# Fusing the norm's row factor into the residual add at the four sub-layer boundaries of a two-layer trunk

## The chip, the cores and the metric

One core of one Trainium2 chip. The metric is the device time of one execution in microseconds; the kernel before has a median of 1366.38 us over three runs (1365.93 to 1366.7).

## What is computed

A trunk of two layers on x of 512 rows by 1024 columns (float32). Layer 0 mixes tokens by retention, layer 1 by differential attention, and each is followed by a SwiGLU FFN, so that there are four sub-layers:

```
def rmsnorm(x, g):
    y = xf * lax.rsqrt(jnp.mean(xf * xf, axis=-1, keepdims=True) + RMS_EPS)
    return y * g
...
for i in range(DEPTH):
    x = x + rmsnorm(mixer(rmsnorm(x, g[0])), g[1])
    x = x + rmsnorm(swiglu(rmsnorm(x, g[2])), g[3])
```

The change touches only the outer norm with its add, `x + rmsnorm(f, g)`. For a row of f it is x + f * r * g: r is one number for each row (the factor 1/sqrt(mean square + eps)), g is one number for each column (the norm's weights).

## The kernel before, in words

The 512 rows are four row tiles t = 0 to 3 of 128 rows, which sit on the partitions. Every product is done as three matmuls of a high and a low part of both sides (L1474 to L1476), so that each weight and each activation is first split: ScalarE writes the high part, VectorE the low part by a subtraction (`low`, L1022).

The four sub-layers end in a "closing" c = 0 to 3 (retention's output product, FFN, attention's output product, FFN), whose result f lies in PSUM: row tile t has banks 2t and 2t+1, 128x1024 float32. TensorE works through the last pieces in the order of `LAST_ROWS`, so the row tiles finish one after another. Between closing c and the first products of the next sub-layer lies a **boundary**. There, for each row tile:

- ScalarE squares f and sums (`post_square`, L698, its instructions at L681); this raises `post_ssq`.
- GpSimd makes the factor r, an add of eps (L595) and a power of -0.5 (L597) on 128x1 (`post`, L603); this raises `post_rstd`.
- VectorE waits for the factor and writes f * r * g to a place of `tmp` (`post_scale`, L1050, instruction L1058), then adds this to x (`post_add`, L1062, L1071; the very last row tile in two halves, L1068). This raises `x_added`.
- The next norm: ScalarE squares x (`pre_square`, L683), GpSimd makes its factor (`pre`, L599), VectorE writes x * r * g_pre to `tmp` (`pre_scale`, L1032, L1042), TensorE turns it by eight transposes into PSUM (`turn_rows`, L1514, L1520), ScalarE takes the high part (`pre_high`, L693) and VectorE the low part (`pre_low`, L1045).

Every engine has its order of work written out by hand in its own `boundary(c)`. VectorE's is at L1073: scale and add for row tile 0, the same for 1, `pre_scale` 0 and 1, a weight's low part, `pre_low` 0, scale 2, `pre_low` 1, add 2, half of another weight's low part, scale 3, add 3, `pre_scale` 2 and 3, `pre_low` 2 and 3. Of that other weight GpSimd makes the first half (L621), between its factors `post(c, 2)` and `pre(c + 1, 2)`; `post(c, 3)` and `pre(c + 1, 3)` come last (L607 to L625). `tmp` has three places; `POST_PLACE` and `pre_place` (L1851, L1854) say which row tile uses which.

TensorE's order: `last_rows` (L1557) puts the turn of row tile 0 before piece (2, 2) and of row tile 1 before piece (1, 3) of the closing. `after_closing` (L1575) then computes the first products of the next sub-layer, first for row tiles 0 and 1 (half 0), with the turns of row tiles 2 and 3 after its third column tile, then for row tiles 2 and 3 (half 1), which waits for the low parts of both (`h_split`). At boundary 2 TensorE's order is its own: the turn of row tile 0 stands in the last `last_rows` call, L1843.

SyncE loads the next `g_post` once `post_scaled` says that the last one was read (L502), and stores x at the end as `x_added` rises (L577 to L583).

Of the kernel before, what the change touches and what calls it, by code (L numbers as in the profile page):

```python
# [10 lines left out]
ALU = mybir.AluOpType  # L11
# [4 lines left out]
D = 1024  # L16
ST = S // P
# [81 lines left out]
def build(nc, A, out):  # L99
# [3 lines left out]
    with ExitStack() as ctx:  # L103
        def sb(name, shape, dt=F32, within=ctx):
            return within.enter_context(nc.sbuf_tensor(name, shape, dt))

        def sem(name):
            return ctx.enter_context(nc.semaphore(name))


        x = sb("x", [P, ST, D])
# [8 lines left out]
        tmp = sb("tmp", [P, 3, D])  # L120
# [3 lines left out]
        rstd = sb("rstd", [P, 16])  # L124
# [11 lines left out]
        g_post = sb("g_post", [P, D])  # L136
# [45 lines left out]
        def bank(b, n=1):  # L182
            return ps[:, b * BANK:(b + n) * BANK]
# [45 lines left out]
        post_ssq = sem("post_ssq")  # L229
        post_ms = sem("post_ms")  # L230
        post_rstd = sem("post_rstd")
        post_scaled = sem("post_scaled")
        x_added = sem("x_added")
        pre_ssq = sem("pre_ssq")
        pre_ms = sem("pre_ms")
# [103 lines left out]
        def spread(src, n):  # L339

            return bass.AP(tensor=src.tensor, offset=src.offset, ap=[[0, P], [1, n]])
# [7 lines left out]
        def weight_parts(slot):  # L349
            return (w_hi[slot][:], w_lo[slot][:]) if slot < 2 else (spare_hi[:], spare_lo[:])  # L350
# [73 lines left out]
        def last_slots(c):  # L424

            a, b = (CLOSERS[c][0] + CLOSERS[c][1] - 1) % 2, (CLOSERS[c][0] + CLOSERS[c][1]) % 2
            return (b, 2, a, b) if c == 1 else (2, b, a, 2)

        def closing_steps(c, step, eng):

            n = CLOSERS[c][1]
            pairs = (n - 4) // 2
            step(0, 0)
            if pairs:
                with eng.Fori(0, pairs) as i:
                    for j in (1, 2):
                        step(2 * i + j, j)
            for i in range(1 + 2 * pairs, n - 3):
                step(i, i)
# [5 lines left out]
        def _(sp):  # L445
            def load(u, slot, src):
                sp.wait_ge(w_split, u - 1 + PRIME)
                k, n = src.shape[1], src.shape[2]
                dst = raw[slot][:, 0:k * n].rearrange("p (k n) -> p k n", k=k)
                sp.dma_start(dst, src).then_inc(raw_in[slot], 16)  # L450
# [35 lines left out]
            def closing(c):  # L486
                u0, n = CLOSERS[c]

                def step(i, par):
                    load(u0 + i, (u0 + par) % 2, close_w[c][:, bass.ds(2 * i, 2), :])  # L490

                if c % 2:
                    sp.wait_ge(t_made, SUMS.at(c // 2, FFN_N - 1, "T3"))
                    sp.wait_ge(form_split, LOWS.at(c // 2, FFN_N - 1, "B11"))
                load(u0, u0 % 2, close_w[c][:, 0:2, :])
                if c % 2:
                    sp.wait_ge(form_split, LOWS.at(c // 2, FFN_N - 1, "T4"))

                gain = A["norm_gains"][c // 2]
                sp.wait_ge(pre_scaled, ST * (c + 1))  # L500
                if c:
                    sp.wait_ge(post_scaled, ST * c)  # L502
                else:
                    sp.wait_ge(qk_split, 2 * RET_HEADS)
                sp.dma_start(g_post[:], spread(gain[2 * (c % 2) + 1], D)).then_inc(gpost_in, 16)
                if c < 3:
                    nxt = A["norm_gains"][(c + 1) // 2][2 * ((c + 1) % 2)]
                    sp.dma_start(g_pre[:], spread(nxt, D)).then_inc(gpre_in, 16)

                def but_first(i, par):  # L510
                    if not (isinstance(i, int) and i == 0):
                        step(i, par)

                closing_steps(c, but_first, sp)
                for i in range(n - 3, n):
                    step(i, i)
# [36 lines left out]
            def bias_tile(head, j):  # L553
                src = bias_tiles[bass.ds(head, 1)].rearrange("a p s -> (a p) s")
                sp.dma_start(nbias[j][:], src).then_inc(nbias_in[j], 16)

            closing(0)
            gate_up(0)
            closing(1)

            sp.wait_ge(hid1_made, seventh(0, FFN_N - 1))
# [18 lines left out]
            for half in range(2):  # L580
                cols = slice(half * D // 2, (half + 1) * D // 2)
# [432 lines left out]
        def _(dve):  # L1014
# [7 lines left out]
            def low(out_ap, whole, high, done):  # L1022

                nc.vector.tensor_tensor(out_ap, whole, high.bitcast(F32), ALU.subtract).then_inc(done, 1)  # L1024

            def prep(u, slot, place=None):

                high, rest = weight_parts(slot if place is None else place)
                dve.wait_ge(w_hi_made, u + 1)
                low(rest, raw[slot][:], high, w_split)  # L1030

            def pre_scale(c, t):  # L1032
                dve.wait_ge(pre_rstd, ST * c + t + 1)
                if t == 0:
                    dve.wait_ge(gpre_in, 16 * (c + 1))
                if c == 0 and t >= 1:
                    dve.wait_ge(pre_turned, t)
                if c and t == 1:
                    dve.wait_ge(x_added, ST * (c - 1) + 1)
                if c and t == 2:  # L1040
                    dve.wait_ge(pre_turned, ST * c + 1)
                nc.vector.scalar_tensor_tensor(out=tmp[:, pre_place(c, t), :], in0=x[:, t, :], scalar=rstd[:, 4 + t:5 + t],  # L1042
                                               in1=g_pre[:], op0=ALU.mult, op1=ALU.mult).then_inc(pre_scaled, 1)

            def pre_low(c, t):  # L1045
                dve.wait_ge(h_hi_made, ST * c + t + 1)
                low(h_lo[:, :, t * P:(t + 1) * P], turned_rows(c, t),
                    h_hi[:, :, t * P:(t + 1) * P], h_split)

            def post_scale(c, t):  # L1050
                dve.wait_ge(post_rstd, ST * c + t + 1)
                if t == 0:
                    dve.wait_ge(gpost_in, 16 * (c + 1))
                if t >= 2:
                    dve.wait_ge(x_added, ST * c + t)
                if t == 3 and c < 3:
                    dve.wait_ge(pre_turned, ST * (c + 1) + 2)
                nc.vector.scalar_tensor_tensor(out=tmp[:, POST_PLACE[t], :], in0=bank(2 * t, 2),  # L1058
                                               scalar=rstd[:, t:t + 1], in1=g_post[:],
                                               op0=ALU.mult, op1=ALU.mult).then_inc(post_scaled, 1)  # L1060

            def post_add(c, t):  # L1062
                dve.wait_ge(post_scaled, ST * c + t + 1)
                dve.wait_ge(x_added, ST * c + t)
                if (c, t) == (3, ST - 1):

                    for cols in (slice(0, D // 2), slice(D // 2, D)):
                        nc.vector.tensor_tensor(x[:, t, cols], x[:, t, cols], tmp[:, POST_PLACE[t], cols], ALU.add)\  # L1068
                            .then_inc(x_added, 1)
                    return  # L1070
                nc.vector.tensor_tensor(x[:, t, :], x[:, t, :], tmp[:, POST_PLACE[t], :], ALU.add).then_inc(x_added, 1)  # L1071

            def boundary(c):  # L1073
                for t in range(2 if c < 3 else ST):
                    post_scale(c, t)
                    post_add(c, t)
                if c == 3:
                    return
                nxt = CLOSERS[c][0] + CLOSERS[c][1]
                slots = last_slots(c)  # L1080
                pre_scale(c + 1, 0)
                pre_scale(c + 1, 1)
                prep(nxt, nxt % 2, slots[2])
                pre_low(c + 1, 0)
                post_scale(c, 2)
                pre_low(c + 1, 1)
                post_add(c, 2)

                dve.wait_ge(w_hi_made, nxt + 2)
                dve.wait_ge(w_pool, c + 1)  # L1090
                high, rest = weight_parts(slots[3])
                low(rest[:, HALF:UNIT], raw[(nxt + 1) % 2][:, HALF:UNIT], high[:, HALF:UNIT], w_split)
                post_scale(c, 3)
                post_add(c, 3)
                pre_scale(c + 1, 2)
                pre_scale(c + 1, 3)
                pre_low(c + 1, 2)
                pre_low(c + 1, 3)
# [179 lines left out]
            for i in range(2):  # L1278
                a, b = lt[:, 128 * i:128 * i + 64], lt[:, 128 * i + 64:128 * i + 128]
                nc.vector.tensor_tensor_reduce(out=junk[:, 64 * i:64 * i + 64],  # L1280
                                               in0=a, in1=b, scale=1.0, scalar=0.0,
                                               op0=ALU.mult, op1=ALU.add, accum_out=lam[:, i:i + 1]).then_inc(lam_sum, 1)
# [568 lines left out]
POST_PLACE = (0, 1, 1, 0)  # L1851
# [58 lines left out]
```

## Time and profile before

| what | value |
|---|---|
| time of the profiled execution | 1366.52 us |
| its span | 1364.7 us |
| median of three runs | 1366.38 us |
| PE busy | 1342.4 us (98%) |
| DVE busy | 806.8 us (59%), 879 instructions |
| ACT busy | 533.4 us (39%) |
| POOL busy | 80.7 us (6%), 129 instructions |
| granted TensorE clock, mean | 0.997 |

The profiled execution's time is its span and 1.8 us around it; it stands 0.14 us above the median. PE is TensorE, DVE VectorE, ACT ScalarE, POOL GpSimd, SP SyncE. A line of the timeline is: start, duration, engine, line, operation, out<-in, shape, and in brackets how long the engine was idle before it and whose end ended that. Where VectorE's instructions follow each other without a wait, the next one's start stands a little ahead of the end of the one before, since they overlap.

### The profile page before, as it was taken

The numbers are of one execution on the slowest core, as the hardware profiler recorded it, in microseconds if no ns is written. First come the engines' busy times: TensorE is split into PE (matmuls) and PEld (weight loads), VectorE is DVE, ScalarE is ACT, GpSimd is POOL, SyncE is SP. The second block draws the span as 40 slices with busy tenths as digits, with TensorE's granted clock in tenths as the row PEclk, the third lists the DMA queues.
The fourth block names the chain that finished last, engine by engine and source line by source line (L and its number), as shares of the span: only waits on it lengthen the run. The fifth ranks groups of instructions, "written<-read, shape, count | busy, mean of one in ns | idle before, by whom it ended". The sixth has DMA issues, their size and how long they took to land.

```text
span 1364.7 us, 19690 instructions
## 1 busy us (share of the span) xinstructions
PE 1342.4 (98%) x8124; PEld 1198.4 (88%) x8124; DVE 806.8 (59%) x879; ACT 533.4 (39%) x670; POOL 80.7 (6%) x129
## 2 busy tenths in 40 slices
PE   7999999999999999999999999999999999999997
PEld 5888888888889899999888898899788999998886
DVE  4634435262357788887333666767568888874342
ACT  4233333233234444443222455456354444443231
POOL 1000000000011000000000211221120000000001
PEclk9999999999999999999999999999999999999999
DMA  6322313341323233323224123223224233323221
GB/s 232 105 83 90 111 61 111 127 151 42 113 93 124 93 94 109 113 89 124 93 92 139 31 70 108 61 86 124 92 81 131 85 109 94 109 63 123 92 93 62
DMA packets 90871, 136.54 MB, mean 100 GB/s; under 512 B 3211, under 2 KB 69003, under 8 KB 90804
## 3 DMA queue, kind: packets, MB, share of 16 engines
q1 hardware_dynamic: 89088, 132.07, 29.8%
q10 hardware_dynamic: 1716, 3.51, 0.7%
q8 instruction: 50, 0.82, 0.3%
q14 instruction: 17, 0.14, 0.0%
HBM read 133.45 MB, written 4.21 MB: 101 GB/s over the span
## 4 chain that ended last, share of the span: by engine, by line
PE 93%; DVE 3%; POOL 1%; ACT 1%; DMA 0%; issue 0%; POOLq 0%; DVEq 0%; SPq 0%; ACTq 0%
PE ps L1474 30%; PE ps L1475 30%; PE ps L1476 30%; PE ps L1740 1%; PE ps L1520 1%; POOL rstd L597 1%; PE ps L1762 1%; PE ps L1761 1%; PE ps L1665 1%; PE ps L1750 0%; DVE tmp L1042 0%; DMA g_pre<-in_norm_gains 0%; DVE tmp L1058 0%; POOL spare_lo L621 0%; ACT junk L681 0%
## 5 line engine op out<-in xcount | busy, mean ns | idle before, releaser
L1024 DVE TENSOR_TENSOR w_lo<-raw,w_hi 128x2048 fp32r<-128x2048 f32 (+1 forms) x81 | 170.4, 2104 | 267.9 <-ACT w_hi L672 247.0
L1474 PE MATMUL ps<-h_hi,w_hi 128*128 128x256 f32 (+1 forms) x704 | 230.8, 328 | 0.0
L1476 PE MATMUL ps<-h_hi,w_lo 128*128 128x256 f32 (+1 forms) x704 | 229.9, 327 | 0.0
L1475 PE MATMUL ps<-h_lo,w_hi 128*128 128x256 f32 (+1 forms) x704 | 229.9, 327 | 0.0
L672 ACT ACTIVATE w_hi<-raw 128x2048 fp32r<-128x2048 f32 x67 | 128.1, 1912 | 208.8 <-PE ps L1476 206.7
L1474 PE MATMUL ps<-w_hi,act_hi 128*128 128x512 f32 x448 | 174.8, 390 | 0.1
L1476 PE MATMUL ps<-w_hi,act_lo 128*128 128x512 f32 x448 | 174.4, 389 | 0.0
L1475 PE MATMUL ps<-w_lo,act_hi 128*128 128x512 f32 x448 | 174.3, 389 | 0.0
L1474 PEld LDWEIGHTS ps<-h_hi,w_hi 128*128 128x128 f32 x704 | 133.9, 190 | 11.5 <-DVE w_lo L1024 0.2
L1476 PEld LDWEIGHTS ps<-h_hi,w_lo 128*128 128x128 f32 x704 | 133.9, 190 | 11.4
L1475 PEld LDWEIGHTS ps<-h_lo,w_hi 128*128 128x128 f32 x704 | 134.0, 190 | 11.0
L1474 PE MATMUL ps<-w_hi,h_hi 128*128 128x512 f32 x256 | 101.0, 395 | 0.0
L1475 PE MATMUL ps<-w_lo,h_hi 128*128 128x512 f32 x256 | 100.4, 392 | 0.0
L1476 PE MATMUL ps<-w_hi,h_lo 128*128 128x512 f32 x256 | 100.2, 391 | 0.0
L1474 PEld LDWEIGHTS ps<-w_hi,act_hi 128*128 128x128 f32 x448 | 84.1, 188 | 17.8 <-issue 0.5
L1476 PEld LDWEIGHTS ps<-w_hi,act_lo 128*128 128x128 f32 x448 | 84.1, 188 | 17.6
L1475 PEld LDWEIGHTS ps<-w_lo,act_hi 128*128 128x128 f32 x448 | 84.1, 188 | 17.1
L769 ACT ACTIVATE w_hi<-w_sum 128x1024 fp32r<-128x1024 f32 x48 | 50.9, 1061 | 121.7 <-DVE w_sum L1157 121.7
L1474 PE MATMUL ps<-act_hi,w_hi 128*128 128x256 f32 x288 | 81.5, 283 | 0.0
L1475 PE MATMUL ps<-act_lo,w_hi 128*128 128x256 f32 x288 | 81.5, 283 | 0.0
L1476 PE MATMUL ps<-act_hi,w_lo 128*128 128x256 f32 x288 | 81.5, 283 | 0.0
L595 POOL TENSOR_TENSOR rstd<-ssq,eps 128x1 f32<-128x1 f32 (+1 forms) x36 | 9.8, 272 | 1106.5 <-ACT junk L681 1106.5
(217 smaller groups left out, 2821.6 us busy)
## 6 DMA issues: line engine op xcount, KB each, us to landing
raw<-in_ret_w_in SPq DMA_DIRECT2D x23, 1024.0 KB, 5.1
raw<-in_ffn_w_down SPq DMA_DIRECT2D x22, 1024.0 KB, 5.0
raw<-in_ffn_w_up SPq DMA_DIRECT2D x24, 512.0 KB, 4.6
raw<-in_ffn_w_gate SPq DMA_DIRECT2D x24, 512.0 KB, 3.9
raw<-in_ret_w_out SPq DMA_DIRECT2D x8, 1024.0 KB, 4.9
raw<-in_diff_w_in SPq DMA_DIRECT2D x8, 1024.0 KB, 5.6
tmp<-in_ffn_w_gate SPq DMA_DIRECT2D x12, 512.0 KB, 4.1
tmp<-in_ffn_w_up SPq DMA_DIRECT2D x12, 512.0 KB, 4.5
```

The lines of the kernel that those rows point to most:

```text
L597: nc.gpsimd.tensor_tensor(out_ap, out_ap, expo[:, 0:cols], ALU.pow).then_inc(done, 1)
L672: nc.scalar.activation(high, raw[slot][:, 0:size], ACT.Copy).then_inc(w_hi_made, 1)
L769: nc.scalar.activation(form(l, f)[0], src, ACT.Copy).then_inc(form_hi_made, 1)
L1024: nc.vector.tensor_tensor(out_ap, whole, high.bitcast(F32), ALU.subtract).then_inc(done, 1)
L1474: nc.tensor.matmul(out_ap, a_hi, b_hi, start=start, stop=False, skip_group_check=shared)
L1475: nc.tensor.matmul(out_ap, a_hi, b_lo, start=False, stop=False, skip_group_check=shared)
L1476: return nc.tensor.matmul(out_ap, a_lo, b_hi, start=False, stop=stop, skip_group_check=shared)
L1520: mm = nc.tensor.transpose(rows[:, k, :], tmp[:, pre_place(c, t), k * P:(k + 1) * P], ident[:])
L1665: mm = nc.tensor.transpose(bank(t)[:, a * P:(a + 1) * P], gated[:, t, a * P:(a + 1) * P], ident[:])
L1740: mm = nc.tensor.matmul(scores(t, i), q, k, start=part == 0, stop=part == 2)
L1761: nc.tensor.matmul(o, aT_hi[:, at], v, start=k == 0, stop=False)
L1762: mm = nc.tensor.matmul(o, aT_lo[:, at], v, start=False, stop=k == t)
```

## The change

VectorE's two instructions for a row tile are cut in another way. `post_gain` multiplies f by the weights g as soon as ScalarE's square is done (`post_ssq`, which rises once the row tile's result is finished and squared) and writes f * g to `tmp`. `post_add` waits for the factor and does x = (f * g) * r + x in one scalar_tensor_tensor; the very last row tile again in two halves. For row tiles 0 and 1 the order becomes gain 0, gain 1, add 0, add 1; for the others gain takes the place of scale. The semaphore `post_scaled` becomes `post_gained`, for SyncE too.

```
-                    sp.wait_ge(post_scaled, ST * c)
+                    sp.wait_ge(post_gained, ST * c)
...
-            def post_scale(c, t):
-                dve.wait_ge(post_rstd, ST * c + t + 1)
+            def post_gain(c, t):
+                dve.wait_ge(post_ssq, ST * c + t + 1)
                 if t == 0:
                     dve.wait_ge(gpost_in, 16 * (c + 1))
                 if t >= 2:
                     dve.wait_ge(x_added, ST * c + t)
                 if t == 3 and c < 3:
                     dve.wait_ge(pre_turned, ST * (c + 1) + 2)
-                nc.vector.scalar_tensor_tensor(out=tmp[:, POST_PLACE[t], :], in0=bank(2 * t, 2),
-                                               scalar=rstd[:, t:t + 1], in1=g_post[:],
-                                               op0=ALU.mult, op1=ALU.mult).then_inc(post_scaled, 1)
+                nc.vector.tensor_tensor(tmp[:, POST_PLACE[t], :], bank(2 * t, 2), g_post[:], ALU.mult).then_inc(post_gained, 1)
 
             def post_add(c, t):
-                dve.wait_ge(post_scaled, ST * c + t + 1)
+                dve.wait_ge(post_gained, ST * c + t + 1)
+                dve.wait_ge(post_rstd, ST * c + t + 1)
                 dve.wait_ge(x_added, ST * c + t)
-                if (c, t) == (3, ST - 1):
-
-                    for cols in (slice(0, D // 2), slice(D // 2, D)):
-                        nc.vector.tensor_tensor(x[:, t, cols], x[:, t, cols], tmp[:, POST_PLACE[t], cols], ALU.add)\
-                            .then_inc(x_added, 1)
-                    return
-                nc.vector.tensor_tensor(x[:, t, :], x[:, t, :], tmp[:, POST_PLACE[t], :], ALU.add).then_inc(x_added, 1)
+                parts = (slice(0, D // 2), slice(D // 2, D)) if (c, t) == (3, ST - 1) else (slice(0, D),)
+                for cols in parts:
+                    nc.vector.scalar_tensor_tensor(out=x[:, t, cols], in0=tmp[:, POST_PLACE[t], cols],
+                                                   scalar=rstd[:, t:t + 1], in1=x[:, t, cols],
+                                                   op0=ALU.mult, op1=ALU.add).then_inc(x_added, 1)
 
             def boundary(c):
-                for t in range(2 if c < 3 else ST):
-                    post_scale(c, t)
-                    post_add(c, t)
+                post_gain(c, 0)
+                post_gain(c, 1)
+                post_add(c, 0)
+                post_add(c, 1)
                 if c == 3:
+                    for t in (2, 3):
+                        post_gain(c, t)
+                        post_add(c, t)
                     return
...
-                post_scale(c, 2)
+                post_gain(c, 2)
...
-                post_scale(c, 3)
+                post_gain(c, 3)
                 post_add(c, 3)
```

## Rows read from the trace of the kernel before

**Rows 1.** The page, section 4: the chain that ended last, shares of the span by engine.

```profile
PE 93%; DVE 3%; POOL 1%; ACT 1%; DMA 0%; issue 0%; POOLq 0%; DVEq 0%; SPq 0%; ACTq 0%
```

**Rows 2.** Waits of PE, whole span: releaser, us in total, times, longest.

```profile
PE ps L1520 <- DVE tmp L1042: 12.4, 5, 8.6
```

**Rows 3.** The chain of waits in order of time, first boundary: start us, us, what.

```profile
409.63 0.87 PE ps L1520 x8
...
416.92 1.93 ACT spare_hi L672
...
421.55 1.51 POOL rstd L597
...
423.30 0.56 POOL rstd L597
...
425.21 1.24 DVE x L1071
...
428.54 1.30 DVE tmp L1042
...
429.89 1.09 PE ps L1520 x8
```

**Rows 4.** Timeline of PE at the turns of rows 2 and 3.

```profile
428.07 1.04 PE L1520 MATMUL ps<-ident,tmp 128*128 128x128 f32 x8
...
430.74 0.36 PE L1474 MATMUL ps<-h_hi,spare_hi 128*128 128x256 f32 x1
...
1019.09 1.09 PE L1520 MATMUL ps<-ident,tmp 128*128 128x128 f32 x8 [0.78 <-DVE tmp L1042]
```

**Rows 5.** VectorE by line and shape: xcount, busy us, mean ns, idle before.

```profile
L1042 DVE SCALAR_TENSOR_TENSOR tmp<-x,rstd,g_pre 128x1024 f32<-128x1024 f32 x16 | 20.5, 1283 | 18.1 <-POOL rstd L597 8.1 <-DMA g_pre<-in_norm_gains 6.3 <-PE ps L1520 3.6
L1024 DVE TENSOR_TENSOR h_lo<-ps,h_hi 128x1024 fp32r<-128x1024 f32 x16 | 19.5, 1220 | 4.5 <-ACT h_hi L695 4.5
...
L1328 DVE SCALAR_TENSOR_TENSOR gated<-ps,rstd,gated 128x512 f32<-128x512 f32 x16 | 12.0, 752 | 41.6 <-ACT gated L891 41.6
```

**Rows 6.** Timelines of VectorE and GpSimd near the kernel's start.

```profile
15.80 1.29 DVE L1042 SCALAR_TENSOR_TENSOR tmp<-x,rstd,g_pre 128x1024 f32<-128x1024 f32 x1 [0.44 <-POOL rstd L597]
17.00 1.22 DVE L1024 TENSOR_TENSOR h_lo<-ps,h_hi 128x1024 fp32r<-128x1024 f32 x1
...
16.16 0.98 POOL L595 TENSOR_TENSOR rstd<-ssq,eps 128x1 f32<-128x1 f32 x1 [0.39 <-ACT junk L681]
17.21 0.55 POOL L597 TENSOR_TENSOR rstd<-rstd,expo 128x1 f32<-128x1 f32 x1
```

**Rows 7.** The square of row tile 1 and the turn of row tile 0, first and third boundary.

```profile
402.42 0.20 ACT L681 ACTIVATION_READ_ACCUMULATOR junk<-ps 128x1 f32 x1
...
409.47 1.04 PE L1520 MATMUL ps<-ident,tmp 128*128 128x128 f32 x8
...
992.99 0.20 ACT L681 ACTIVATION_READ_ACCUMULATOR junk<-ps 128x1 f32 x1
...
998.68 1.03 PE L1520 MATMUL ps<-ident,tmp 128*128 128x128 f32 x8
```

**Rows 8.** Timelines, first boundary: VectorE, then the first product of PE's half 1.

```profile
423.89 1.28 DVE L1058 SCALAR_TENSOR_TENSOR tmp<-ps,rstd,g_post 128x1024 f32<-128x1024 f32 x1 [1.23 <-POOL rstd L597]
...
430.20 1.23 DVE L1024 TENSOR_TENSOR h_lo<-ps,h_hi 128x1024 fp32r<-128x1024 f32 x1 [0.37 <-ACT h_hi L695]
432.07 1.23 DVE L1024 TENSOR_TENSOR h_lo<-ps,h_hi 128x1024 fp32r<-128x1024 f32 x1 [0.65 <-ACT h_hi L695]
...
433.69 0.28 PE L1474 MATMUL ps<-h_hi,w_hi 128*128 128x256 f32 x1
```

**Rows 9.** Timelines of ScalarE and VectorE at the end.

```profile
1358.46 0.19 ACT L681 ACTIVATION_READ_ACCUMULATOR junk<-ps 128x1 f32 x1
...
1359.58 1.28 DVE L1058 SCALAR_TENSOR_TENSOR tmp<-ps,rstd,g_post 128x1024 f32<-128x1024 f32 x1 [2.89 <-POOL rstd L597]
1360.90 1.29 DVE L1068 TENSOR_TENSOR x<-x,tmp 128x512 f32<-128x512 f32 x2
```

More of the change, by code:

```diff
@@ L231, in build @@
         post_rstd = sem("post_rstd")
-        post_scaled = sem("post_scaled")
+        post_gained = sem("post_gained")
         x_added = sem("x_added")
```

## The prediction

> **What bounds the kernel now.** Read the chain by engine first: TensorE holds 93% of it and VectorE 3% [rows 1]. So a change on VectorE can only pay where TensorE stands still. The waits of TensorE say where that is: almost all of its idle time is spent at the turns, for the `tmp` that `pre_scale` writes, five times, 12.4 us, of which 8.6 is one wait at the start of the kernel [rows 2]. Three of the others are the turns of row tile 3 at the boundaries. The chain in order of time shows one of them link by link [rows 3]: a high part on ScalarE at 416.92, GpSimd's work up to the factor of f at 423.30, then scale, add (425.21), square and factor of x, `pre_scale` (428.54) and the turn at 429.89. The turn of row tile 2 began at 428.07, and the matmul behind both turns at 430.74 [rows 4]. A turn that waits for nothing takes 0.87 us [rows 3], so the two would need 1.74 and took 2.67: about 0.95 us are lost, and some hundredths more because a turn started from rest takes longer. I take 1.0. Its idle time of 0.78 is smaller, since the transposes overlap. The last boundary has the same [rows 4]; the three differ by no more than hundredths, so one set stands for all. Behind closing 3 no product follows, and the chain runs through square, factor, scale and the two half adds to the output [rows 9].
>
> **The change part by part.** All times are those of the profiled execution (span 1364.7, time 1366.52 us, 0.14 above the median).
>
> Gain and add as instructions. Neither form stands in the trace. The gain reads PSUM and an SBUF tile: the nearest row is the low part of h at 1.220 us, the other bound the old scale at 1.28 [rows 5, 8]. I take 1.22. The add becomes a scalar_tensor_tensor with both tiles in SBUF and a factor by row: `pre_scale` is just that, 1.283 [rows 5]. Below lies the old add at 1.24 [rows 3]; above, both old instructions in one, 1.28 and 1.24, if it ran at half rate: 2.52. I take 1.28, the nearest row in form. VectorE's work for a row tile stays 2.5 us; what changes is how much stands behind the factor.
>
> Row tile 3, boundaries 0 to 2. The old scale had been idle for 1.23 until the factor, thus from 422.66 on [rows 8]. `post_gain` waits only for the square, and for the half low part before it in VectorE's order: it starts at about 422.6 and ends at 423.8, ahead of the factor at 423.30 + 0.56 = 423.86 [rows 3]. At a price of 1.28 it would end at 423.85, just hidden still. The add then starts at 423.89 and x is there at 425.17 in place of 425.21 + 1.24 = 426.45: 1.28 earlier. ScalarE's square, GpSimd's factor and `pre_scale` follow as before, so the `tmp` of row tile 3 is ready at 428.55 in place of 429.84, and the turn of row tile 2 holds TensorE until 428.07 + 0.87 = 428.94. The stall is gone with 0.35 to spare: **1.0 us less each**. What is late next: half 1 waits for the low parts of row tiles 2 and 3, and begins at 433.69 now, 432.69 then [rows 8]. ScalarE's high part moves with the turn, by 0.95, so the last low could start at 432.07 - 0.95 = 431.12; but VectorE is still in the one before, started at 430.20, and can take the next some 1.14 later, 431.34, and ends at 432.57 [rows 8]. (An instruction hides about 0.08 of its length under the next: 15.80 to 17.00 is 1.20 for one of 1.28 [rows 6].) That leaves 0.1 less the hand-over. I charge nothing and keep 0.1 per boundary for the range.
>
> Row tiles 0 and 1, paired. Add 0 now stands behind gain 1, and so behind the square of row tile 1. At boundary 0 that square ends at 402.62 [rows 7]; gain 1 starts at 402.66, add 0 at 403.80 and ends at 405.08. From the end of an add to the start of `pre_scale` are 428.54 - 426.45 = 2.09, and from there to the turn 429.89 - 428.54 = 1.35 [rows 3]: the turn of row tile 0 could begin at 408.52. TensorE comes to it at 409.47 [rows 7], so 0.95 is left and the delay costs nothing; boundary 1 has the same order and distances. At boundary 2 the square ends at 993.19 and the same sum (5.90) gives 999.09, while TensorE comes to the turn at 998.68 [rows 7]: it now waits 0.4, with the start from rest **0.45 us more**. What that moves, the freed weight slot and all that hangs on it up to row tile 3, moves by the same, so the gain there is not touched. Behind the waiting gain 1, VectorE holds only the two adds and `pre_scale`. With the add at 2.52 the turns of boundaries 0 and 1 would come late too, by 0.3.
>
> GpSimd beside it. Its factor of x for row tile 1 falls under `pre_scale` 0, two SBUF tiles. In the trace such an instruction holds GpSimd up: an add of 128x1 begun at 16.16 takes 0.98, until `pre_scale` has ended at 17.09, while the power at 17.21 runs its 0.55 under a VectorE instruction that reads PSUM [rows 6]. So that factor comes up to 1 us later; its turn is the second one, 2.6 us of products behind the first, which covers it. The factors of f run under gains, which read PSUM, and are not held.
>
> The end. The square of f is done at 1358.65 [rows 9]. The gain runs 1358.69 to 1359.91, beside GpSimd's factor, which is ready at 1359.55. The old half adds began at 1360.90 and ended at 1362.19 [rows 9]; the new ones begin at 1359.95. A half of the new form is nearest to a 128x512 with a row factor, 0.75 [rows 5], two of them 0.67 + 0.75 = 1.42: ended at 1361.37, **0.8 us less**. Row tiles 0 to 2 of closing 3 have microseconds until their stores matter. SyncE's load of the weights moves with its semaphore and is no nearer to a need.
>
> Sum: 3 x 1.0 - 0.45 + 0.8 = 3.35 us less, 1366.52 - 3.4 = **1363.1 us**. (From the median it would be 1363.0.) No change means here within 0.2%, 2.7 us, about what a measurement of this kernel can tell; the forecast is 0.6 us beyond that line.
>
> **The rivals.**
>
> A half-way case: part of it is given back. Half 1 could wait for the last low part (0.1 spare, above), a low that comes 0.3 late at each boundary costs 0.9; or work behind the boundary that was hidden by a few tenths stands out once TensorE comes 1 us earlier, since VectorE's queue moves only by about 0.8. For it: two spares of 0.1 and less. Against it: the list from which [rows 2] come has no wait of TensorE inside either FFN stage, and two single ones in attention. With one or two of the three stalls lost, or 0.3 to 0.7 at each, the time is 1363.7 to 1365.2.
>
> Gain and factor one after the other. If the gain kept GpSimd out, nothing would overlap. GpSimd's power at 421.55 lasts until 423.06, since the half low part (two SBUF tiles) runs until 422.66 [rows 3, 8]. If the gain held it on to 423.79, it would end at 424.19 and the factor come 0.80 later, 424.99; x would be there at 426.30, 0.15 earlier than now. Three times 0.15, less 0.45, and 0.03 at the end by the same count: 1366.5, no change. Against it stands the row at 17.21 [rows 6]. The Trainium skill (SBUF — State Buffer, Who interferes with whom) says that a VectorE instruction with at most one SBUF input does not contend with GpSimd, and one with two SBUF inputs does with a GpSimd instruction that reads SBUF; this kernel's trace agrees with both, by the 0.55 and the 0.98. Against the change itself speaks another sentence of it (VectorE: DVE Perf Modes, Rules for kernel authors): "Don't try to fuse for perf", minimize the count. The count stays at two for each row tile, so by that rule there is no gain, 1366.5 as well. The rows say that the gain is not in the length of the work but in its place ahead of the factor.
>
> Slower: the in-place add runs at half rate, 2.52 in place of 1.28, 1.24 more. Then at row tile 3 x is there at 426.41, as now, but the turn is no earlier: of the 1.0 at most 0.1 is left. At row tile 0 the turns come late by 0.3, 0.3 and 1.7. At the end 2 halves cost 1.24 more: 0.4 slower than now. Together 0.3 + 0.3 + 1.7 + 0.4 - 0.2 = 2.5 slower, with the starts from rest some 2.8: 1369.3. It decides from about 2.1 us for the add on, where the five places eat 3.35. Against it: `pre_scale` is the same form at 1.283 sixteen times.
>
> That the change doesn't do what it says would show in a gain that begins after the factor. Only its place behind the half low part could do that, and there it has 0.07.
>
> **How the numbers follow.** My forecast 0.74 (its own range 1362.5 to 1363.7: no loss at boundary 2, or 0.1 to 0.2 lost at each low); half-way 0.13; one after the other, or no gain by the rule, 0.09; slower 0.04. Faster by over 0.2%: 0.69 of the forecast (0.05 of it ends above 1363.65) and 0.08 of the half-way case, 0.77. Within 0.2%: 0.05 + 0.05 + 0.09 = 0.19. Slower 0.04. The range 1362.4 to 1364.6 holds the forecast and two thirds of the half-way case, 0.8.
>
> **What would show it.** Right: the turn of row tile 3 with no wait; the add of row tile 3 starting within 0.05 of the factor, about 2.5 behind the half low part; a new wait of some 0.4 before the turn of row tile 0 at boundary 2 and none at 0 and 1; gains at 1.22, adds at 1.28; the last chain without a gain after the factor. Wrong: a power of GpSimd longer than 1.0 beside a gain (one after the other); a wait for h_lo at half 1 (half-way); adds near 2.5 (slower).

## The result, and the profile after

The changed kernel takes **1361.79 us**, the median of 7 runs (1361.2 to 1364.48), against 1366.38 of the kernel before (7 runs, 1365.93 to 1366.7): a ratio of 0.9968 with a 95% interval of 0.9957 to 0.9979, so 4.6 us less. Forecast were 1363.1 and a range of 1362.4 to 1364.6. The sign held; the time lies 0.6 us below the range, and so below the forecast's own case (1362.5 to 1363.7) too.

One thing must be known before the trace is read. The profiled execution of the changed kernel is the highest of its seven, 1364.48 us (span 1362.7, mean granted clock 0.998); the others lie at 1361.2 to 1362.23. The seven runs of the kernel before beside it have no such spread. So two questions are to be kept apart: whether the edited chain did what was forecast, and what else moved.

The first is answered by the lines that stood in the rows of before. The waits of TensorE in the profile after (releaser, us in total, times, longest):

```profile
PE ps L1522 <- DVE tmp L1042: 10.4, 3, 8.5
PE ps L1742 <- DVE k_lo L1024: 1.7, 1, 1.7
PE ps L1770 <- DVE o_n L1404: 0.6, 1, 0.6
```

The turn (now L1522) waits three times in place of five, 10.4 us in place of 12.4 [rows 2]. VectorE and GpSimd at the first boundary (on the timeline, with the idle time before an instruction and its releaser in brackets):

```profile
401.08 1.22 DVE L1059 TENSOR_TENSOR tmp<-ps,g_post 128x1024 f32<-128x1024 f32 x1 [9.37 <-ACT junk L681]
403.81 1.22 DVE L1059 TENSOR_TENSOR tmp<-ps,g_post 128x1024 f32<-128x1024 f32 x1 [1.50 <-ACT junk L681]
404.95 2.70 DVE L1067 SCALAR_TENSOR_TENSOR x<-tmp,rstd,x 128x1024 f32<-128x1024 f32 x2
408.35 1.28 DVE L1042 SCALAR_TENSOR_TENSOR tmp<-x,rstd,g_pre 128x1024 f32<-128x1024 f32 x1 [0.71 <-POOL rstd L597]
...
423.73 1.22 DVE L1059 TENSOR_TENSOR tmp<-ps,g_post 128x1024 f32<-128x1024 f32 x1
425.10 1.28 DVE L1067 SCALAR_TENSOR_TENSOR x<-tmp,rstd,x 128x1024 f32<-128x1024 f32 x1 [0.15 <-DVE tmp L1059]
426.30 1.28 DVE L1042 SCALAR_TENSOR_TENSOR tmp<-x,rstd,g_pre 128x1024 f32<-128x1024 f32 x1
...
431.36 2.36 DVE L1024 TENSOR_TENSOR h_lo<-ps,h_hi 128x1024 fp32r<-128x1024 f32 x2 [1.58 <-ACT h_hi L695]
```

```profile
404.12 0.56 POOL L597 TENSOR_TENSOR rstd<-rstd,expo 128x1 f32<-128x1 f32 x1
...
408.90 0.78 POOL L595 TENSOR_TENSOR rstd<-ssq,eps 128x1 f32<-128x1 f32 x1 [0.59 <-ACT junk L681]
...
424.45 0.55 POOL L597 TENSOR_TENSOR rstd<-rstd,expo 128x1 f32<-128x1 f32 x1
```

The gains take 1.22. The gain of row tile 3 starts at 423.73, as soon as the half low part is out of the way, and GpSimd's power at 424.45 runs its 0.55 beside it, not held. Its own gain ends at 424.95, the factor is there at 425.00, and the add starts at 425.10. The bracket of that row names the gain, 0.15, but what the add waits for is the factor, which came last. The end of the kernel shows it, where the factor is early: there GpSimd's power

```profile
1357.86 0.55 POOL L597 TENSOR_TENSOR rstd<-rstd,expo 128x1 f32<-128x1 f32 x1
```

is done at 1358.41, the gain at 1358.77, and the adds start at 1358.81, 0.04 behind the gain (rows below). At row tile 3 the add starts 0.09 behind the factor at each of the three boundaries, in this trace as in those of a1, a2, a3, c2 and c4 below. The add takes 1.28, and GpSimd's add of eps at 408.90 is held for 0.78 by `pre_scale` beside it, as the 0.98 of [rows 6]. That a VectorE instruction with two SBUF inputs holds such a GpSimd instruction up, and one with a single SBUF input doesn't, is what the Trainium skill says (SBUF — State Buffer, Who interferes with whom); this kernel's trace agrees on both sides, 0.78 under `pre_scale` and 0.55 under the gain.

TensorE at the turns, first and third boundary:

```profile
429.23 1.91 PE L1522 MATMUL ps<-ident,tmp 128*128 128x128 f32 x16
...
998.47 1.09 PE L1522 MATMUL ps<-ident,tmp 128*128 128x128 f32 x8 [0.27 <-DVE tmp L1042]
```

At 429.23 both turns, of row tiles 2 and 3, run as one group of 16 transposes in 1.91 us with no bracket: the 0.95 of idle time between them [rows 3, 4] is gone. At 998.47 the turn of row tile 0 waits 0.27, which it had not done [rows 7].

At the end, the gain stands ahead of the factor and nothing but the two half adds behind it, where the old scale stood behind it too [rows 9]:

```profile
1357.55 1.22 DVE L1059 TENSOR_TENSOR tmp<-ps,g_post 128x1024 f32<-128x1024 f32 x1 [2.90 <-ACT junk L681]
1358.81 1.42 DVE L1067 SCALAR_TENSOR_TENSOR x<-tmp,rstd,x 128x512 f32<-128x512 f32 x2
```

Now what else moved. Taken where ScalarE starts to square the finished row tiles, the profile after stands 1.16 us *later* than before already at the first boundary, ahead of any edited instruction; the boundaries then take off 0.98, 0.98 and 0.51 and the end 0.82, and 0.17 are added between. The sum of the edited places is 3.3, close to the forecast; yet the profiled execution is only 2.0 faster, and the median 4.6. What the profiled execution lacks is the late head, 1.16, and the 0.17; what the median has more is looked at next. Both are TensorE's clock, the head as far as the durations in the last section show. The windows at attention's first scores, where TensorE rests 1.7 us for `k_lo` (L1742, L1740 before); the column that matters is PEclk, the granted clock:

```profile
core 0: us, PE busy (x) PEld busy (x) DVE busy (x) ACT busy (x) POOL busy (x), PEclk, DMA share, GB/s
795.00:800.00 5.00, 3.30 (x26) 2.91 (x26) 0.88 (x2) 3.05 (x3) 0.00 (x0) 0.81 0.98 326
800.00:805.00 5.00, 5.00 (x41) 4.78 (x38) 3.75 (x18) 3.98 (x12) 0.00 (x0) 0.85 0.28 89
```

```profile
795.00:800.00 5.00, 3.27 (x24) 3.09 (x24) 0.69 (x1) 3.75 (x3) 0.00 (x0) 0.70 1.05 357
800.00:805.00 5.00, 5.00 (x42) 4.79 (x42) 4.26 (x18) 3.79 (x14) 0.00 (x0) 0.96 0.09 29
```

```profile
795.00:800.00 5.00, 4.26 (x42) 4.03 (x43) 2.27 (x11) 3.90 (x7) 0.00 (x0) 1.00 0.91 300
800.00:805.00 5.00, 5.00 (x44) 5.00 (x43) 4.07 (x13) 5.00 (x13) 0.82 (x2) 1.00 0.19 56
```

The first is the kernel before, the second the profiled execution after, the third the changed kernel again (the run `a1_again` below, 1361.85 us, a typical one of it). The first two show part of the stretch behind the rest at the lower of the two clock levels, 1.2 in place of 2.4 GHz, and the third none. Matmuls of the same form there say the same, one row of two from each of these three traces in the same order:

```profile
798.40 0.65 PE L1740 MATMUL ps<-k_lo,q_hi 64*128 64x512 f32 x2
```

```profile
797.87 0.69 PE L1742 MATMUL ps<-k_lo,q_hi 64*128 64x512 f32 x2
```

```profile
795.74 0.35 PE L1742 MATMUL ps<-k_hi,q_hi 64*128 64x256 f32 x2 [1.73 <-DVE k_lo L1024]
...
796.41 0.40 PE L1742 MATMUL ps<-k_lo,q_hi 64*128 64x512 f32 x2
```

0.65 and 0.69 against 0.40 us for two. In the two at half clock the rest ended at 797.59 and 796.83, in the third at 795.74, and it is as long in all (1.70, 1.73 and 1.73). What the stretch costs is the difference of two shifts: `a1_again` stands 1.85 us ahead of the kernel before when the rest ends (795.74 against 797.59) and 3.26 ahead behind the stretch, so 1.4 us.

### The profile page after: what moved, and what is told of

Same layout as the page of the kernel before. It is cut to its first block and busy times, and to the rows that moved or that the text cites. A ratio compares the mean times of both kernels' runs of the same rounds, so it can differ in the third digit from the quotient of the medians.

```text
span 1362.7 us, 19690 instructions
## 1 busy us (share of the span) xinstructions
PE 1343.3 (99%) x8124; PEld 1199.8 (88%) x8124; DVE 805.8 (59%) x879; ACT 532.8 (39%) x670; POOL 80.4 (6%) x129
```

## The experiments

The first theory is called A, or **position**, in what follows: the chain is worth its 3.3 us, and the earlier start of attention moves its rest to where the clock stays up, which brings the other 1.4. Its rivals put those 1.4 us elsewhere: in something that has no tie to where attention starts, be it the chain itself or chance from run to run, or in another rest, one that the change took away at a boundary. They differ from A in what they expect once the time of attention's start is changed and nothing else. Four kernels went together on each of three chips with the kernel before beside them, which had medians of 1366.66 (17 runs), 1366.44 (33) and 1366.45 (22). The line numbers of the variants differ by a few.

### a1_again: the changed kernel, again

No edit.

> The changed kernel once more, for the profile of a typical run. Theory A (chain plus clock): the chain itself gives 3.1 us (1.0 at each of boundaries 0 to 2, 0.8 at the end, less 0.5 at boundary 2), and what the runs show beyond that, 1.5 us, is TensorE's clock: in most runs of the changed kernel the stretch at half clock behind its 1.7 us wait before the first attention scores (from about 797 us) is missing. So: about 1361.8 us, mean granted clock 0.999 or more, and all of the first attention products at full speed. Rival B (all in the chain): about 1361.8 us with the same stretch at half clock as in both profiles so far (mean clock 0.997 to 0.998), so that the chain gives 4.6 us through a link that I have not counted.

1361.89 us, the median of 6 runs (1361.16 to 1364.2), ratio 0.9968 (0.9956 to 0.9980). Its profile is the one without the stretch shown above, and the clock of its runs is 0.999 or 1.0 but for one, at 1364.20, with 0.998. So the change's usual time has no stretch, and its profiled execution had one. Where it stands against the kernel before: +0.07 us ahead of the first boundary, −0.90 behind it, −1.85 at the end of attention's rest, −3.26 behind the stretch, −3.76 behind the third boundary, −4.59 at the end of the last add.

### a2_unpaired: without the pairing of row tiles 0 and 1

```
-                post_gain(c, 0)
-                post_gain(c, 1)
-                post_add(c, 0)
-                post_add(c, 1)
+                for t in (0, 1):
+                    post_gain(c, t)
+                    post_add(c, t)
```

> The change without its new order: gain 0, add 0, gain 1, add 1. Theory A: the turn of row tile 0 at boundary 2 waits for nothing any more (0.3 us of idle time gone), all else as in the changed kernel: 0.45 us less than that, 1361.3 us. Rival B (the pairing is where the uncounted gain comes from): 1 us or more above the changed kernel, 1363 us.

1361.40 us (5 runs, 1361.03 to 1362.19), ratio 0.9962 (0.9948 to 0.9975). The turn of row tile 0 at the third boundary starts without a wait, and trace against trace, pairing costs 0.47 there and nothing at the first two boundaries. The medians say 0.49, though the runs of the two kernels overlap. The forecast's 0.45 for this is confirmed as a mechanism and, by the traces, as a size.

### a3_tile3_only: the new cut for row tile 3 of closings 0 to 2 alone

```
+            fused = lambda c, t: c < 3 and t == 3
...
+                dve.wait_ge(post_ssq if fused(c, t) else post_rstd, ST * c + t + 1)
...
```

(Where `fused` is false, the two old instructions stand, unpaired.)

> The kernel before with only row tile 3 of boundaries 0 to 2 in the new form. Theory A: 3.0 us less than the kernel before, 1363.4 us, and 1.5 less still if the stretch at half clock is missing, 1361.9. No wait of TensorE at any turn of row tile 3. Rival B (the gain sits in row tiles 0 to 2 or the end): under 2 us less, above 1364.4.

1362.18 us (6 runs, 1361.6 to 1362.82), ratio 0.9967 (0.9955 to 0.9979). Against before its trace stands 0.98 ahead after each of the three boundaries, and 1.40 more behind attention's rest, where it too shows full clock. So three edited instruction pairs alone already bring the clock with them: 3 × 0.98 + 1.4 = 4.3 of the 4.5 measured. Without the edits at row tile 0 and the end the stretch is gone as well, so they are not what takes it away.

### a4_end_only: the new cut for the last row tile alone

The same with `fused = lambda c, t: c == 3 and t == 3`.

> The kernel before with only the last row tile of the last sub-layer in the new form. Theory A: 0.8 us less than before, 1365.6 us; everything ahead of 1358 us as in the kernel before, the stretch at half clock too. Rival B (the rest of the 4.6 is at the end, in the stores): 2 us less, 1364.4.

1365.31 us (11 runs, 1363.48 to 1366.21), ratio 0.9987 (0.9978 to 0.9996). The median is 1.35 lower, more than the 0.8 expected; but the runs fall into two groups, four at 1363.5 to 1363.9 with a clock of 0.999 or 1.0 and seven at 1365.3 to 1366.2 with 0.998. The kernel before has the same two on the later chips, 10 of its 79 runs below 1365 (1364.3 to 1364.8) and the others at 1365.7 to 1367.4. Group against group a4 is 0.8 to 0.95 lower. This is what the end is worth. That the lower group is the one without the stretch is read from its time and clock, since only one run of a kernel has a trace; by that reading the kernel before pays it in 69 runs of 79.

That reading is argued, not shown, and it is a loose one. The groups lie 2.0 us apart here and 2.6 in b1 below, while the stretch costs 1.4 to 1.6 between traces, so they differ in something besides it; the head of the kernel, which varies by up to 1.3 us (last section), is the other term that the traces show. And the mean clock of a run counts more than the stretch: the trace of a3 has none, and its mean is 0.998, because the granted clock also falls at the end, behind TensorE's last matmul, where nothing waits for it:

```profile
1350.00:1355.00 5.00, 3.80 (x17) 2.81 (x15) 2.51 (x2) 1.11 (x2) 0.41 (x1) 1.00 0.24 97
1355.00:1360.00 5.00, 0.00 (x0) 0.00 (x0) 2.58 (x3) 0.00 (x0) 0.74 (x2) 0.60 0.27 102
```

### b1 and b2: attention moved later by work that nobody waits for

If position decides, the changed kernel must get its stretch back when it is put where the old one was. Both kernels repeat the turn of row tile 0 at boundary 1, which adds TensorE work of 0.87 us a time; b1 is the kernel before with it twice, b2 the changed one with it three times (1.74 more).

```
-                for k in range(KT):
+                for k in [*range(KT)] * (2 if (c, t) == (2, 0) else 1):
```

(b2 has 3 in place of 2.)

> The kernel before, with the eight transposes of row tile 0 at boundary 1 done twice: the same result, 0.87 us more work on TensorE 35 us ahead of the wait at attention's first scores. Theory A (the half-clock stretch behind that wait depends on when the wait comes, not on what the kernel does there): 0.87 us more if the stretch stays, 1367.5 us; 0.6 us less than before, 1366.0, in runs in which the move makes it vanish, with a mean clock of 0.999. Rival C (the stretch vanished in the changed kernel because its turn of row tile 3 no longer waits at boundary 1, less rest ahead of the same wait): the stretch stays in every run, 1367.5 us.

> The changed kernel, with the eight transposes of row tile 0 at boundary 1 done three times: 1.74 us more work, which brings attention's first wait back to within 0.2 us of where it is in the kernel before (it came 1.9 us earlier). The turn of row tile 3 still waits for nothing. Theory A (position): the half-clock stretch is back in all or nearly all runs, 1361.9 + 1.74 + 1.5 = 1365.1 us. Rival C (rest at boundary 1): no stretch, 1363.6 us. Rival B (a gain of the chain that I have not counted): 1363.6 us as well.

b1: 1365.82 us (11 runs: six at 1365.3 to 1365.8 with a clock of 0.999, five at 1367.7 to 1368.4), ratio 1.0004 (0.9995 to 1.0013). With 0.87 us more to do the median is 0.6 *lower*, but the ratio, which weighs all runs, shows no difference: a median says little where runs fall into two groups. By its groups more than half of the runs have lost the stretch, against 7 of 33 of the kernel before on this chip; this is read from times alone. (Its trace is of a run of the upper group, 1368.03, and shows the stretch.) b2: 1365.18 (11 runs, 1363.06 to 1365.49), ratio 0.9989 (0.9980 to 0.9998), 3.3 above the changed kernel for 1.74 of added work. The other 1.5 is the stretch, which its trace shows again:

```profile
795.00:800.00 5.00, 3.30 (x32) 3.01 (x33) 1.20 (x2) 2.29 (x3) 0.00 (x0) 0.94 1.00 321
800.00:805.00 5.00, 5.00 (x34) 4.78 (x34) 4.28 (x18) 5.00 (x14) 0.00 (x0) 0.72 0.33 103
```

The wait at the third boundary and every edited instruction stayed as they were, and only attention came later. So the rivals fell here: without a tie to when attention starts b2 would have cost its 1.74 us of work and no more. By the times the stretch is the rule in its 11 runs, and the exception (2) in the 13 of the changed kernel. Traces show it for one run of b2; of the changed kernel they show one run with it and one without.

### b3 and b4: the rest itself taken away by order

Both compute the first v tiles of group 0 ahead of the attention scores that wait for `k_lo`, b3 in the kernel before and b4 in the changed one.

```
+                if ahead_of_scores:
+                    pe.wait_ge(k_split, GROUP)
+                    attention_scores(head, 0)
...
+            group(0, True)
+            with pe.Fori(1, GROUPS - 1) as g:
+                group(g)
```

> The kernel before, with TensorE doing the first half of the values of the first attention group ahead of its scores, so that it does not rest while the keys' low part is made. The wait of 1.7 us is gone, and with it the half-clock stretch. Theory A: up to 1.7 + 1.5 us less than before, 1363.5, if the softmax behind the scores has cover enough; a wait of TensorE for the maps of the first head takes some of it back if not. The mean clock is 0.999 or more in every run. Rival (the stretch has nothing to do with that wait): it stays.

> The same edit on the changed kernel. Theory A: with the wait gone from both, the clock no longer differs between them, and the change is worth its chain alone: 3.1 us less than the kernel before with the same edit. Rival B (4.6 us in the chain): 4.6 us less than that. About 1360.4 us; the fastest of all so far if the edit costs nothing.

Both expectations missed by some 3 to 5 us. b3: 1366.67 us (11 runs, 1365.82 to 1368.67), ratio 1.0008 (0.9999 to 1.0017); its clock is 0.999 as expected in nine runs, and 0.997 and 0.998 in the two at 1368.6. b4: 1365.19 (11 runs, 1364.09 to 1365.55), ratio 0.9992 (0.9983 to 1.0001). The waits of TensorE in b4, and three windows of it, tell why: the rest of 1.7 is gone, and a longer one stands in its place, where the attention maps are turned:

```profile
PE ps L1522 <- DVE tmp L1042: 10.3, 3, 8.6
PE ps L1752 <- issue: 2.9, 1, 2.9
PE ps L1770 <- DVE o_n L1404: 0.6, 1, 0.6
```

```profile
795.00:800.00 5.00, 5.00 (x44) 5.00 (x43) 0.69 (x1) 3.51 (x3) 0.00 (x0) 1.00 1.02 337
800.00:805.00 5.00, 5.00 (x49) 4.66 (x48) 2.28 (x10) 1.77 (x7) 0.00 (x0) 1.00 0.05 15
820.00:825.00 5.00, 5.00 (x18) 4.04 (x17) 3.80 (x6) 2.21 (x6) 2.73 (x4) 0.66 0.84 251
```

No work was saved, it was done earlier and then waited for. And behind the new rest b4 has a stretch at half clock of its own (0.66 at 820 to 825), which b3 does not show. Here the change is worth 1.5 us in the medians. Between the two traces the chain gives its 3.3 and the new stretch takes back 1.7: the clock can also take away what the chain gave.

### c1, c2 and c3: the rest filled

The most direct form: 14 transposes of the identity into a bank that nobody reads, in the 1.7 us where TensorE would rest. c1 is the kernel before, c2 the changed one, c3 the changed one without pairing.

```
             after_closing(1)
+            for i in range(14):
+                nc.tensor.transpose(bank(5)[:, i % 4 * P:(i % 4 + 1) * P], ident[:], ident[:])
             pe.wait_ge(k_split, GROUP)
```

> The kernel before, with 14 transposes of the identity (1.5 us of work whose result nobody reads) issued on TensorE ahead of its wait for the keys' low part, where it otherwise rests for 1.7 us. The products of the kernel are the same. Theory A (the rest is what the clock falls on): the rest shrinks to 0.2 us, no stretch at half clock in any run, mean clock 0.999 or more: 1.5 to 2.1 us less than the kernel before in its usual runs, 1364.6 us, and one mode in place of two. Rival (the stretch belongs to the kind of products there, 64 rows, or to a power limit): 1366.5 us, the stretch stays.

> The same 14 transposes in the changed kernel. Theory A: without the rest its clock is that of the kernel before with the same edit, and the difference between the two is the chain alone: 3.1 us less than that kernel, 1361.5 us, and none of its runs at 1364. Rival B (4.6 us in the chain): 4.6 us less.

> The change without the pairing, and with the 14 transposes: the fastest that the runs so far point to. Theory A: 0.45 us less than the changed kernel with the transposes, 1361.0 us. If the pairing does not matter once the clock is the same, no difference between the two.

| kernel | median, us | runs | ratio (95%) |
|---|---|---|---|
| c1 | 1365.53 | 11, 1364.5 to 1365.88 | 0.9995 (0.9986 to 1.0004) |
| c2 | 1361.99 | 6, 1361.32 to 1362.78 | 0.9969 (0.9957 to 0.9981) |
| c3 | 1361.38 | 5, 1360.57 to 1362.0 | 0.9964 (0.9950 to 0.9977) |

c1's waits of TensorE, in which the rest at L1740 is down to 0.2, and its windows, which are free of the stretch that the kernel before has there:

```profile
PE ps L1520 <- DVE tmp L1042: 12.2, 5, 8.4
...
PE ps L1740 <- issue: 0.2, 1, 0.2
```

```profile
795.00:800.00 5.00, 4.83 (x49) 4.36 (x47) 1.16 (x2) 2.69 (x3) 0.00 (x0) 1.00 0.97 322
800.00:805.00 5.00, 5.00 (x43) 5.00 (x43) 4.77 (x18) 5.00 (x16) 0.00 (x0) 1.00 0.32 101
```

c1's profiled execution stands 1.5 ahead of the kernel before between the second boundary and the end of attention, by nothing but the clock. With the stretch out of both, c1 against c2 is the change alone. The shifts over the three boundaries and the end are −0.97, −0.98, −0.48 and −0.83, **3.26 us in all**, and the medians differ by 3.54. The ends of the last adds differ by 3.95, of which 0.68 stand already at the first boundary, ahead of the edit (below, on the head). c1's median missed its expectation of 1364.6 by 0.9: it is only 0.9 below the kernel before, not 1.5 or more, and the interval of its ratio includes no change. Its clock missed too: 0.999 or more was expected, and ten of its 11 runs have 0.998, the profiled one among them, with the full clock of the windows above. So a mean of 0.998 doesn't tell that a run had the stretch. And those ten runs lie at 1365.2 to 1365.9, for the most part between the two groups of the kernel before. c3 is 0.6 below c2, once more the price of the pairing, and level with a2_unpaired: filling brings nothing to a kernel that has no stretch there. The best version found is thus the change without pairing, filled or not, 1361.4 us.

### c4_after_more1: half the delay of b2

The changed kernel with the turn twice (0.87 us more).

> The changed kernel with the eight transposes of row tile 0 at boundary 1 done twice, half of what the run with three times did: 0.87 us more work, and attention's wait 1.0 us earlier than in the kernel before in place of 1.9. Theory A (position decides): both modes are possible, 1362.8 us without the stretch, 1364.3 with it; more runs with it than in the changed kernel (2 of 13), fewer than with three times (about 10 of 11). Rival C (rest at boundary 1 decides): 1362.8 us in all but a few.

1363.58 us (11 runs, 1362.8 to 1364.0), ratio 0.9978 (0.9969 to 0.9987): 1.8 above the changed kernel for 0.87 of work, with clocks of 0.999 in seven runs and 0.998 in four, and no two groups as in b1 or a4. Expected were 1362.8 for runs without the stretch and 1364.3 for those with it. The profiled run took 1363.58 without any: 0.87 of work and a head that is 0.86 later than in the trace of `a1_again` account for it. So its times don't tell the two kinds of run apart, and how often the stretch comes at a place between the two can't be read from them.

## Why the prediction was right, and where it failed

**Row tile 3, 3 × 1.0**: right, mechanism and size. Measured 0.98, 0.98 and, with the new wait ahead of it, 0.48 to 0.51 for boundary 2; both turns run as one group; a3, without the pairing, has 0.98 or 0.99 at all three.

**Gain 1.22, add 1.28, just as long as `pre_scale`**: right. So "slower" fell. The power of GpSimd beside the gain took 0.55, so "one after the other" fell too, and with it the case in which nothing is gained because the count of instructions stays at two. One detail was off: the add of row tile 3 starts 0.09 behind the factor, not within 0.05 of it. It is the factor that it waits for, as forecast; the gain had ended 0.05 earlier.

**The pairing, + 0.45 at boundary 2 and nothing at 0 and 1**: right. The wait was 0.27, not 0.4, and the cost 0.47 (a1 against a2) and 0.50 (c2 against c3) between traces, 0.49 between medians.

**The end, 0.8**: right, 0.82 to 0.83.

**No loss in half 1**: right. The list of TensorE's waits has no `h_lo`, although the last two low parts now run back to back (2.36 for two at 431.36). The half-way rival fell.

**The sum's bridge to the measured time failed.** The sum was 3.35 and measured 3.26. But it was taken off the time of the profiled execution ("All times are those of the profiled execution"), and nothing outside the four edited places was given a change: every matmul there was taken at its duration of that execution. TensorE's clock did not stay. In its trace the kernel before pays 1.4 to 1.5 us of half clock behind the rest at attention's scores, and by the times, as far as they tell, so do most of its runs. The changed kernel's rest begins about 1.9 us earlier, and most of its runs don't pay it: the trace of a1 and those of the variants a2 and a3 show the stretch absent, b2 shows it back for a delay of 1.74, c1 shows it absent without any of the change. So 1366.38 − 3.26 − 1.4 = 1361.7, against 1361.79; the two traces that stand nearest to their medians, the kernel before (1366.52) and a1 (1361.85), differ by just these two terms, with heads within 0.07. That the sum comes out for the medians too takes their usual heads to be alike, which is not shown. The step that failed is this one: a term for the clock outside the edited places was put at nothing, without a reason, and it was worth 1.4 us. No rival held it, neither as a gain nor as a loss, and so the range stopped 0.6 short; b4 shows that the same unpriced term can have the other sign.

The term was there to be seen: the clock column showed 0.81 and 0.85 in two windows of a kernel whose mean is 0.997, directly behind a rest of TensorE that the change would move by 2 us. A case "the stretch comes or goes with the shift", 1.5 us either way, belonged among the rivals, and this view held its place and its size.

**What stays open.** What decides, run by run, whether the stretch comes. By the times position shifts the odds (b1, b2, a3), but c4, at half the delay, shows no clear share, and no kernel here moved the rest in small steps. Nor is it the place counted from the start of the span alone: over the nine traces with this rest of 1.7 us it ended at 795.74 (a1), 796.29 (a3), 796.54 (a2) and 797.43 (c4) without a stretch behind it, and at 796.83 (the first trace after), 797.59 (before), 797.89 (b2), 798.06 (a4) and 799.06 (b1) with one, so that c4 and the first trace after stand in the wrong order. Open, too, is why c1 gained only 0.9 in the median, with 1.5 for the stretch in its trace: its runs may have had the longer head of the last section (the trace of the kernel before has one of the short ones, 5.34), which is argued, not shown, but for the profiled run.

## What to carry to other kernels

Work that does not need a late value belongs ahead of the wait for it: the count and length of the instructions stayed the same here, and 1.28 us of VectorE moved from behind the factor to beside it, which gave 3.8 us at four places (3 × 0.98 and 0.83), of which the pairing took back 0.5. Before pairing two row tiles to fill a wait, look whether the first has a consumer that comes on time; here the pairing cost 0.5 us at one boundary and gave nothing at the others. And read the granted clock in windows around each rest of the bounding engine: where a stretch at half clock stands behind one, a change that moves the rest can add or take away more than a third of what it was made for, and a forecast needs a case for it.

## What the runs showed of the hardware

**A rest of 1.7 us can be followed by half clock, and where it falls matters, not only how long it is.** The same wait, 1.70 to 1.73 us, was followed by granted clocks of 0.81 and 0.85, by 0.70 and 0.96, or by 1.00 and 1.00 in the same two windows. The two traces of the changed kernel itself are one of each kind. The Trainium skill (TensorE: Matmul & The Clock Gate, Part 1: The HAM clock gate) says that the monitor of TensorE's activity runs freely and isn't reset when a kernel starts; run-to-run differences of one kernel, as between the first trace after (1364.48) and a1 (1361.85), are what that would give, and no run here shows the monitor itself.

**The head of the kernel varies by up to 1.3 us from trace to trace.** The first matmuls of 128x512 take 0.63 us each, 0.43 apart, later 0.39 to 0.40, 0.23 apart; 512 columns in 0.43 us are 1.2 GHz. The clock column shows 1.00 in these windows, so this is read from the durations alone. The same matmuls in the trace of c2 and in the first trace after:

```profile
15.95 0.79 PE L1476 MATMUL ps<-w_hi,h_hi 128*128 128x512 f32 x1
...
18.67 0.63 PE L1476 MATMUL ps<-w_hi,h_hi 128*128 128x512 f32 x1
...
19.39 0.40 PE L1478 MATMUL ps<-w_hi,h_lo 128*128 128x512 f32 x1
...
21.11 0.47 PE L1476 MATMUL ps<-w_hi,h_hi 128*128 128x512 f32 x1
```

```profile
16.17 0.79 PE L1476 MATMUL ps<-w_hi,h_hi 128*128 128x512 f32 x1
...
21.03 0.63 PE L1478 MATMUL ps<-w_hi,h_lo 128*128 128x512 f32 x1
...
22.61 0.48 PE L1476 MATMUL ps<-w_hi,h_hi 128*128 128x512 f32 x1
```

From the first product to the one behind the next turn c2 takes 21.11 − 15.95 = 5.16 us and the first trace after 22.61 − 16.17 = 6.44; the 14 traces of this study, the kernel before with 5.34 among them, all lie between these two. 6.44 − 5.34 = 1.10 is nearly all of the 1.16 by which the first trace after came late to the first boundary, and c1's 5.84 less c2's 5.16 is the 0.68 that was set aside there. So a difference of two traces is read boundary by boundary, not from their ends.
